# Three modulation sections of layer 1 computed inside layer 0's merge, with merge results over seven PSUM banks

## The chip, the cores and the metric

One Trainium2 chip, one of its cores. The metric is the device time of one execution in microseconds, as the median of several runs. Matrix products run on TensorE, elementwise work on VectorE, ScalarE and GpSimd, and SyncE (SP) issues the weight loads to the DMA queues. The engines run their own instruction lists and meet only at semaphores.

## The reference, cut to what matters

Two layers of a diffusion backbone over 256 latent and 256 context tokens of width 1024, in float32. Per layer:

```
mod  = silu(c) @ w_mod[l] + b_mod[l]          # 6 sections of 1024: sh_a sc_a gt_a sh_f sc_f gt_f
modc = silu(c_ctx) @ w_mod[l] + b_mod[l]
h, hc = modln(x, g_attn, sh_a, sc_a), modln(xc, g_attn, csh_a, csc_a)
y = merge_branches(conv, neighbourhood attention, window attention; gates = h @ w_in[...gates])
    # m = g_a*(y_a@w_a) + g_b*(y_b@w_b) + g_c*(y_c@w_c);  y = m @ w_o
x = x + gt_a * y
h2 = modln(x, g_ffn, sh_f, sc_f)
x = x + gt_f * hier_moe(h2)                   # 32 experts, top 1 group, top 2 experts in it
```

The modulation depends on `c` and `c_ctx` alone, so a section can be computed at any time before it is used. Sections are numbered in the order of `split`: in the kernel (1, 1) and (1, 0) are layer 1's attention scale and shift, (l, 5) is the gate on layer l's experts.

## The kernel before

**Weights come as one stream.** `weight_stream` (L128) writes out the order of all weight chunks, 1 MB each (a branch chunk 1 MB in three pieces). SP issues their loads in this order into a ring of six slots. The load of chunk j waits until chunk j - 6 is used up (`released`, L646): a modulation chunk when TensorE has multiplied it, a projection, gate or branch chunk when VectorE has made the last low part of it, an expert's chunk when the products with it are done. A few expert chunks go to buffers of their own (`load_spare`, `load_spare_up`), issued by SP between the others and each behind a wait of its own.

**A modulation section** is four chunks of the stream. `mod` (L954) is one chunk on TensorE: 8 float32 products with 32 stationary columns (`cond32`), which the hardware runs as 16 instructions in four column groups of the array, into one PSUM bank that a section's four chunks share. The first chunk of a section waits until the section before is taken out of the bank (`mod_out`, L958 and L959), except for the sections of `ROUTE_BANK` (L565), which have banks of their own. `mod_add` (L1935) on VectorE adds the bias and raises `mod_out`. `MODS` (L116) gives the order of sections, and counts on `mod_done` and `mod_out` go by it.

**Split products.** Projection, gate, branch and output weights are float32 products made of three passes: ScalarE rounds an eighth of a chunk to a high part (`split_w`, L1635), VectorE subtracts to get the low part (`split_w`, L2040), and TensorE multiplies high by high, high by low, low by high (`split_units`, L1018). ScalarE and VectorE run four eighths (`AHEAD`) in front of TensorE and reuse four buffers, so the split of an eighth waits until TensorE is done with the eighth four before it (`unit_read`, L580). `split_ahead` (L593) makes the last four eighths of one chunk and the first four of the next.

**Merge of a layer** (`merge`, L1179; `gates` on ScalarE L1700 and VectorE L2151): four times, three gate chunks and one branch chunk. Each gate chunk gives two results, each branch chunk six, of 128 x 512 in layer 0. Results go round the eight PSUM banks (`q % 8`); before a bank is written again, TensorE waits for ScalarE's sigmoid (`sig_ready`) or VectorE's product (`gated`) that read it. At the end the merged channels are split into `h_hi` and `h_lo` for the output projection (`out_proj`, L1218), whose results also go round the banks.

**From the projection to the experts of layer 0.** The order on TensorE stands at L1520 to L1541: `out_proj`, `ffn_columns` (turns the normalization's scale and shift into columns), the section (0, 5), `turn_h` (the normalized tokens turned), `route` (router logits), `turn_rows` of two tiles, the section (1, 1), `ranks`, `turn_rows` of the other two, the section (1, 0), and `experts`, which begins with `first_x` (L1333: the first expert rows picked by a one-hot product). In layer 1 the section (1, 5) stands ahead of `ranks`. VectorE's side: `ffn_norm` (L2006: statistics, copies of the columns, scaling, `mod_add` of (0, 5), columns applied), `route` (L2232: a chain of small selections that ends in `pick_ready`), `place` (L2338: slots; it holds one `mod_add` and ends in the one-hot rows, `sel_first`), `mod_add` of (1, 0), `rest_rows` (`th_lo`). ScalarE copies the turned rows to `th_hi` (L1766), which `first_x` waits for.

**Experts:** pairs of experts, each with gate, up and down chunks, 96 of 1 MB per layer, of which the ring holds one pair.

Of the kernel before, what the change touches and what calls it, by code (L numbers as in the profile page):

```python
# [20 lines left out]
KD = D // P  # L21
# [93 lines left out]
MOD_ROUTE = [[(0, 5), (1, 1), (1, 0)], [(1, 5)]]  # L115
MODS = [(0, 1), (0, 0)] + MOD_IN[0] + MOD_ROUTE[0] + MOD_IN[1] + MOD_ROUTE[1]  # L116
# [11 lines left out]
def weight_stream():  # L128
# [3 lines left out]
    for l in range(DEPTH):  # L132
# [4 lines left out]
        for n in range(4):  # L137
            out += [("gate", l, 3 * n + b) for b in range(3)] + [("branch", l, n)]
        out += [("wo", l, c) for c in range(4)]
        out += [("mod", k, 4 * sec + j) for k, sec in MOD_ROUTE[l] for j in range(4)]  # L140
# [145 lines left out]
def program(nc, t, out):  # L286
    ctx = ExitStack()
    with ctx:
# [276 lines left out]
        ROUTE_BANK = {(0, 5): 7, (1, 1): 7, (1, 0): 6, (1, 5): 7}  # L565

        def mod_bank(l, sec):

            return ROUTE_BANK.get((l, sec), MOD_BANK)

# [380 lines left out]
        def _(pe):  # L951
            mm, turn = nc.tensor.matmul, nc.tensor.transpose

            def mod(l, sec, j2):  # L954
# [3 lines left out]
                if n and j2 == 0 and (l, sec) not in ROUTE_BANK:  # L958
                    pe.wait_ge(mod_out, n)  # L959
# [8 lines left out]
            def turn_h(l):  # L968

                pe.wait_ge(f_col_ready, 2 * (l + 1))  # L970
                for tt in range(QT[l]):
# [3 lines left out]
                    for k in range(KD):  # L975
                        if l == 0 and tt == 2 and k == 6:
                            pe.wait_ge(mod_out, MOD_AT[(0, 5)] + 1)
# [6 lines left out]
            def ffn_columns(l):  # L984

                pe.wait_ge(upd_ready, 4 * (QT0[l] + QT[l]) - 6)
# [192 lines left out]
            def merge(l):  # L1179
                n = QN[l]  # L1180

                def bank(pair, r):

                    q = 12 * pair + r
                    if q >= 8:
                        pr, rr = divmod(q - 8, 12)
# [4 lines left out]
                    return banks[:, q % 8, 0:n]  # L1191

                for pair in range(4):
                    for b in range(3):
                        split_units(("gate", l, 3 * pair + b), [(bank(pair, 2 * b + half), half) for half in range(2)],
                                    chan_sides({0: n, 1: n}), gate_done)
                    if pair == 0:
# [20 lines left out]
            def out_proj(l):  # L1218

                for c in range(4):  # L1220
                    outs = []
                    for tt in range(QT[l]):
# [3 lines left out]
                        outs.append((banks[:, r % 8, 0:CW], tt))  # L1226
# [106 lines left out]
            def first_x(l):  # L1333
# [6 lines left out]
                for tt in range(nt):  # L1340
                    pe.wait_ge(th_hi_ready, QT0[l] + tt + 1)
                    pe.wait_ge(sel_first, QT0[l] + tt + 1)
                    for k in (0, 1, 2, 3, 4, 5, 7, 6):
                        for key in MOD_ROUTE[l][1 - l:]:
                            if tt == 0 and k == ROUTE_BANK[key]:
                                pe.wait_ge(mod_out, MOD_AT[key] + 1)
# [151 lines left out]
            for l in range(DEPTH):  # L1498
# [23 lines left out]

                ffn_columns(l)
                pe.wait_ge(upd_ready, 4 * (QT0[l] + QT[l]))
                if l == 0:
                    for j2 in range(4):
                        mod(0, 5, j2)
# [4 lines left out]
                for k, sec in MOD_ROUTE[l][1 - l:2 - l]:  # L1532
                    for j2 in range(4):
                        mod(k, sec, j2)
# [386 lines left out]
        def _(dve):  # L1921
# [84 lines left out]
            def ffn_norm(l):  # L2006
# [19 lines left out]
                if l == 0:  # L2026
                    mod_add(0, 5)
# [643 lines left out]
```

## Time and profile before

| | |
|---|---|
| runs | 1337.29, 1340.93, 1342.76 us |
| median | 1340.93 us |
| span of the profiled execution, first to last instruction | 1334.4 us |
| TensorE busy | 1211.1 us, 91% |
| VectorE busy | 645.5 us, 48% |
| ScalarE busy | 440.0 us, 33% |
| GpSimd busy | 167.2 us, 13% |
| read from and written to device memory | 330.53 MB, 28.86 MB |
| mean granted TensorE clock | 0.983 |

The profile comes from one execution. Its own total isn't listed apart from the span; the runs' times hold the launch as well. Times in a row are microseconds from the span's start unless marked ns. A timeline row gives start, length, engine, line of the kernel, operation, tiles written and read, shape, and how many instructions were put together; in brackets stands the idle time before it and what ended that. "issue" there means that no instruction in the trace released it. A length of a matmul is modelled: the next one often begins before it ends. Line 1030 is a projection or gate product, 964 a modulation product, 991 the columns, 980 the turning of the normalized tokens, 1264 to 1269 the ranks, 1347 and 1351 `first_x`, 1288 an expert's gate or up.

### The profile page before, as it was taken

Reading aid. Unit: us, or ns where it says so; the run is one execution under the profiler, and the core shown is the slowest. Engines: PE = TensorE matmul, PEld = TensorE weight load, DVE = VectorE, ACT = ScalarE, POOL = GpSimd, SP = SyncE. Lnnn points to the kernel's source line nnn. Section 1 sums busy time; section 2 is a strip of 40 time slices with the busy share of each in tenths; the row PEclk is TensorE's granted clock in tenths of the full one; section 3 lists DMA queues with packets and bytes.
Section 4 is the critical chain, followed back from the end, with each engine's and each line's share of the span. In section 5 each row is a group of like instructions: output and inputs, shape, how many; then the busy total and the mean of one; then the engine's idle time right before and its main releaser. Section 6 shows DMA issues by size and latency. Waiting matters only on the chain.

```text
span 1334.4 us, 22176 instructions
## 1 busy us (share of the span) xinstructions
PE 1211.1 (91%) x8966; PEld 926.1 (69%) x8966; DVE 645.5 (48%) x1503; ACT 440.0 (33%) x1049; POOL 167.2 (13%) x208
## 2 busy tenths in 40 slices
PE   5899987999999999899999879999999888889986
PEld 2787854788888967666666449875998865555652
DVE  1544786464345453422222185578767645324334
ACT  3533366533334351000010175356666610000001
POOL 1810000111010210100010221000111100000001
PEclk9899999999999999999999999999999889999998
DMA  9995145423323279999999996338664989999995
GB/s 354 315 354 172 64 140 188 148 95 95 95 95 127 96 266 418 364 404 412 415 378 386 398 253 156 117 123 278 194 187 133 361 327 418 419 416 414 385 374 190
DMA packets 131832, 351.15 MB, mean 263 GB/s; under 512 B 23054, under 2 KB 84726, under 8 KB 108561
## 3 DMA queue, kind: packets, MB, share of 16 engines
q1 hardware_dynamic: 118144, 317.69, 64.4%
q0 software_dynamic: 12304, 30.37, 6.8%
q10 hardware_dynamic: 1280, 1.66, 0.4%
q8 instruction: 73, 1.20, 0.4%
q14 instruction: 31, 0.25, 0.1%
HBM read 330.53 MB, written 28.86 MB: 269 GB/s over the span
## 4 chain that ended last, share of the span: by engine, by line
PE 80%; DVE 8%; DMA 4%; issue 4%; ACT 2%; POOL 1%; SPq 0%; DVEq 0%; ACTq 0%; POOLq 0%
PE banks L1030 34%; PE banks L1288 16%; PE banks L1302 8%; PE banks L1280 6%; PE banks L1211 4%; PE banks L964 3%; PE banks L1136 2%; PE banks L1151 2%; PE banks L1121 1%; DMA expert_rows<-arena,rows_u 1%; DMA ring<-in_w_in 1%; DMA ring<-in_w_mod 1%; DMA ring<-in_w_e_up 1%; DVE w_lo_r L2044 1%; DVE arena L2463 1%
## 5 line engine op out<-in xcount | busy, mean ns | idle before, releaser
L2044 DVE TENSOR_TENSOR w_lo_r<-ring,w_hi_r 128x256 fp32r<-128x256 f32 x480 | 223.0, 475 | 229.5 <-ACT w_hi_r L1643 228.3
L1643 ACT ACTIVATE w_hi_r<-ring 128x256 fp32r<-128x256 f32 x480 | 197.5, 416 | 302.7 <-PE banks L1030 255.3
L1288 PE MATMUL banks<-ring,arena 128*64 128x256 f32 x2016 | 230.9, 381 | 28.1 <-issue 14.1
L1030 PE MATMUL banks<-h_hi_r,w_hi_r 128*128 128x512 f32 (+1 forms) x640 | 221.0, 345 | 6.7 <-DVE h_lo_r L1990 6.5
L1288 PEld LDWEIGHTS banks<-ring,arena 128*64 128x64 f32 x2016 | 162.0, 137 | 86.6 <-issue 36.7
L1030 PE MATMUL banks<-h_lo_r,w_hi_r 128*128 128x512 f32 (+1 forms) x640 | 219.2, 343 | 0.0
L1030 PE MATMUL banks<-h_hi_r,w_lo_r 128*128 128x512 f32 (+1 forms) x640 | 219.1, 342 | 0.0
L1030 PEld LDWEIGHTS banks<-h_hi_r,w_hi_r 128*128 128x128 f32 x640 | 121.7, 190 | 23.7 <-ACT arena L1613 5.0
L1030 PEld LDWEIGHTS banks<-h_lo_r,w_hi_r 128*128 128x128 f32 x640 | 121.8, 190 | 13.8
L1030 PEld LDWEIGHTS banks<-h_hi_r,w_lo_r 128*128 128x128 f32 x640 | 121.6, 190 | 13.9
L1302 PE MATMUL banks<-ring,att 128*64 128x512 f32 x424 | 118.2, 601 | 13.9 <-DVE att L2448 7.4
L1780 ACT ACTIVATE arena<-banks 128x256 f32<-128x256 f32 x32 | 12.3, 384 | 284.7 <-PE banks L1288 284.6
L2441 DVE TENSOR_TENSOR arena<-arena,banks 128x256 f32<-128x256 f32 x32 | 13.5, 421 | 184.5 <-PE banks L1288 178.2
L1030 PE MATMUL banks<-w_hi_r,h_hi_r 128*128 128x256 f32 x320 | 92.9, 290 | 6.4 <-DVE w_lo_r L2044 4.8
L1030 PE MATMUL banks<-w_lo_r,h_hi_r 128*128 128x256 f32 x320 | 91.9, 287 | 0.0
L1030 PE MATMUL banks<-w_hi_r,h_lo_r 128*128 128x256 f32 x320 | 91.8, 287 | 0.0
L1302 PEld LDWEIGHTS banks<-ring,att 128*64 128x64 f32 x424 | 36.6, 137 | 72.5 <-issue 70.1
L1280 PE MATMUL banks<-att_r,h_hi_r 128*128 128x256 f32 x336 | 85.4, 293 | 0.0
L1280 PE MATMUL banks<-att_r,h_lo_r 128*128 128x256 f32 x336 | 81.2, 281 | 0.0
L904 POOL DMA_INDIRECT expert_rows<-arena,rows_u x30 | 29.5, 984 | 396.1 <-ACT arena L1789 167.9
L1280 PEld LDWEIGHTS banks<-att_r,h_hi_r 128*128 128x128 f32 x336 | 63.4, 189 | 16.7 <-issue 16.7
L964 PE MATMUL banks<-ring,cond 128*32 128x256 f32 x768 | 54.8, 419 | 16.7 <-DMA ring<-in_w_mod 15.4
(274 smaller groups left out, 1714.6 us busy)
## 6 DMA issues: line engine op xcount, KB each, us to landing
ring<-in_w_e_gate SPq DMA_DIRECT2D x64, 1024.0 KB, 9.7
ring<-in_w_e_up SPq DMA_DIRECT2D x62, 1024.0 KB, 9.0
ring<-in_w_e_down SPq DMA_DIRECT2D x53, 1024.0 KB, 11.4
ring<-in_w_mod SPq DMA_DIRECT2D x48, 1024.0 KB, 5.8
ring<-in_w_in SPq DMA_DIRECT2D x38, 1024.0 KB, 8.1
expert_rows<-att POOLq DMA_DIRECT2D x23, 512.0 KB, 20.3
ring<-in_w_o SPq DMA_DIRECT2D x8, 1024.0 KB, 5.2
ring<-in_w_branch SPq DMA_DIRECT2D x8, 640.0 KB, 4.6
```

The source lines that it names most:

```text
L904: pool.indirect_dma_start(out=yd, out_offset=bass.IndirectOffsetOnAxis(ap=rows_u[:, p:p + 1], axis=0), in_=y_sb[n % 2], in_offset=None, bo ...
L964: ins = mm(banks[32 * q:32 * q + 32, mod_bank(l, sec), 0:CW], cond32[:, 2 * j2 + k, :], w[:, k, q * CW:(q + 1) * CW], start=j2 == 0 and k ...
L1030: ins = mm(out_ap, a, b, start=k == 0 and p_ == 0, stop=k == KD - 1 and p_ == 2)
L1136: ins = turn(banks[:, 4 + b, q * P:(q + 1) * P], S[s % 3][:, b, q * P:(q + 1) * P], ident)
L1151: ins = mm(banks[HD * e:HD * e + HD, O_BANK, 0:2 * P], vals[:, t0 + q, v0:v0 + HD], PT[e][:, q, :], start=q == 0, stop=q == n - 1)
L1211: ins = mm(outs[half], wt, y, start=k == BRANCH[b][0] and p_ == 0, stop=k == BRANCH[b][-1] and p_ == 2)
L1280: ins = mm(out, h[:, tt, k * P:(k + 1) * P], picked[:, tt, :], start=tt == 0 and h is th_hi, stop=tt == QT[l] - 1 and h is th_lo)
L1288: ins = mm(banks[e * CAP:(e + 1) * CAP, bank, 0:DE], x[:, k, e * CAP:(e + 1) * CAP], w[:, k * DE:(k + 1) * DE], start=k == 0, stop=k == KD ...
L1302: ins = mm(banks[e * CAP:(e + 1) * CAP, Y_BANK + half, :], rows[:, k, e * CAP:(e + 1) * CAP], w[k][:, half * 512:half * 512 + 512], start= ...
L1643: fn(w_hi[:, u % AHEAD, :, :], chunk(key)[:, q * KU:(q + 1) * KU, :], ACT.Copy).then_inc(w_hi_ready, 1)
L2044: v.tensor_tensor(w_lo[:, u % AHEAD, :, :], chunk(key)[:, q * KU:(q + 1) * KU, :], w_hi[:, u % AHEAD, :, :].bitcast(F32), ALU.subtract).th ...
L2441: v.tensor_tensor(hid[n % 2], act_g[n % 2], banks[:, U_BANK, 0:DE], ALU.mult).then_inc(hid_ready, 1)
```

## The change

- The sections (1, 1), (1, 0) and (1, 5) leave the two routings. Chunk g of these twelve stands behind gate chunk g of layer 0's merge, in the stream and on TensorE. VectorE adds the first section behind the `split_ahead` of gate 4, the second behind that of gate 8, the third in the last branch chunk.
- Bank 7 is kept for modulation in layer 0's merge, so its results go round seven banks; the output projection of layer 0 uses the banks in the order of `WO_BANKS`, since others are free there.
- The section (0, 5) goes ahead of `ffn_columns`, into bank 6, which the projection leaves early. Its `mod_add` goes to the front of `ffn_norm`.
- The exception for sections in the routing falls: the first chunk of each section waits for `mod_out`.

```diff
-MOD_ROUTE = [[(0, 5), (1, 1), (1, 0)], [(1, 5)]]
-MODS = [(0, 1), (0, 0)] + MOD_IN[0] + MOD_ROUTE[0] + MOD_IN[1] + MOD_ROUTE[1]
+MOD_MERGE = [(1, 1), (1, 0), (1, 5)]
+MODS = [(0, 1), (0, 0)] + MOD_IN[0] + MOD_MERGE + [(0, 5)] + MOD_IN[1]
...
 def weight_stream():
         for n in range(4):
-            out += [("gate", l, 3 * n + b) for b in range(3)] + [("branch", l, n)]
+            for g in range(3 * n, 3 * n + 3):
+                out.append(("gate", l, g))
+                if l == 0:
+                    k, sec = MOD_MERGE[g // 4]
+                    out.append(("mod", k, 4 * sec + g % 4))
+            out.append(("branch", l, n))
         out += [("wo", l, c) for c in range(4)]
-        out += [("mod", k, 4 * sec + j) for k, sec in MOD_ROUTE[l] for j in range(4)]
+        if l == 0:
+            out += [("mod", 0, 4 * 5 + j) for j in range(4)]
...
-        ROUTE_BANK = {(0, 5): 7, (1, 1): 7, (1, 0): 6, (1, 5): 7}
+        ROUTE_MOD_BANK = 6
+        MERGE_BANKS = [7, 8]
+        WO_BANKS = [[6, 0, 1, 7, 2, 3, 4, 5], list(range(8))]
...
 def mod (TensorE)
-                if n and j2 == 0 and (l, sec) not in ROUTE_BANK:
+                if n and j2 == 0:
                     pe.wait_ge(mod_out, n)
...
 def merge (TensorE)
-                    if q >= 8:
-                        pr, rr = divmod(q - 8, 12)
+                    if q >= MERGE_BANKS[l]:
+                        pr, rr = divmod(q - MERGE_BANKS[l], 12)
...
-                    return banks[:, q % 8, 0:n]
+                    return banks[:, q % MERGE_BANKS[l], 0:n]
...
                         split_units(("gate", l, 3 * pair + b), [(bank(pair, 2 * b + half), half) for half in range(2)],
                                     chan_sides({0: n, 1: n}), gate_done)
+                        if l == 0:
+                            j = 3 * pair + b
+                            mod(*MOD_MERGE[j // 4], j % 4)
...
 the order on TensorE
                 out_proj(l)
+                if l == 0:
+                    pe.wait_ge(upd_ready, 8 + WO_BANKS[0].index(ROUTE_MOD_BANK) + 1)
+                    for j2 in range(4):
+                        mod(0, 5, j2)
                 ffn_columns(l)
                 pe.wait_ge(upd_ready, 4 * (QT0[l] + QT[l]))
-                if l == 0:
-                    for j2 in range(4):
-                        mod(0, 5, j2)
                 turn_h(l)
                 route(l)
                 if l == 0:
                     turn_rows((0, 1))
-                for k, sec in MOD_ROUTE[l][1 - l:2 - l]:
-                    for j2 in range(4):
-                        mod(k, sec, j2)
                 ranks(l)
                 if l == 0:
                     turn_rows((2, 3))
-                for k, sec in MOD_ROUTE[l][2 - l:]:
-                    for j2 in range(4):
-                        mod(k, sec, j2)
                 experts(l)
...
 VectorE
             def ffn_norm(l):
+                if l == 0:
+                    mod_add(0, 5)
                 dve.wait_ge(f_sq_done, 4 * (QT0[l] + nt))
...
             def gates(l):
                         split_ahead(split_w, ("gate", l, g), AFTER[("gate", l, g)])
+                        if l == 0 and g in (4, 8):
+                            mod_add(*MOD_MERGE[g // 4 - 1])
...
                 split_w(branch, 5)
+                if l == 0:
+                    mod_add(*MOD_MERGE[2])
                 product(0)
...
             def place(l, later):
-                    mod_add(*MOD_ROUTE[l][1 - l])
```

`first_x` no longer waits for `mod_out` and takes the banks in plain order; in `turn_h` the wait for (0, 5) moves from the third tile to the first, and `ffn_columns` waits for one more result of the projection.

## Rows read from the trace of the kernel before

**Rows 1.** The stage table: us, each engine's busy time and count, granted clock, DMA share, GB/s

```profile
243.00:417.20 174.20, 174.20 (x770) 144.27 (x770) 82.99 (x161) 70.47 (x162) 22.32 (x21) 1.00 0.29 91
...
508.80:765.00 256.20, 236.79 (x1892) 162.11 (x1892) 63.16 (x169) 22.95 (x34) 25.73 (x29) 1.00 0.99 396
```

**Rows 2.** Timeline of TensorE, one modulation chunk: start us, us, engine, line, operation, tiles, count

```profile
240.92 1.07 PE L964 MATMUL banks<-ring,cond 128*32 128x256 f32 x16
```

**Rows 3.** Timeline of TensorE, the end of gate chunk 4 and the start of the next

```profile
308.14 0.39 PE L1030 MATMUL banks<-h_hi_r,w_lo_r 128*128 128x512 f32 x1
308.37 0.39 PE L1030 MATMUL banks<-h_hi_r,w_hi_r 128*128 128x512 f32 x1
```

**Rows 4.** Timeline of TensorE, from the output projection to the columns

```profile
467.13 0.28 PE L1030 MATMUL banks<-w_lo_r,h_hi_r 128*128 128x256 f32 x1
467.34 0.36 PE L991 MATMUL banks<-consts,modr 128*32 128x2 f32 x11
```

**Rows 5.** Timelines of ScalarE and VectorE at the end of gate chunk 4

```profile
308.56 0.42 ACT L1643 ACTIVATE w_hi_r<-ring 128x256 fp32r<-128x256 f32 x1 [0.94 <-PE banks L1030]
...
309.02 0.43 DVE L2044 TENSOR_TENSOR w_lo_r<-ring,w_hi_r 128x256 fp32r<-128x256 f32 x1 [0.94 <-ACT w_hi_r L1643]
```

**Rows 6.** Timelines: a modulation sum on VectorE; TensorE in the projection's first chunk, with its wait

```profile
1076.40 0.42 DVE L1941 TENSOR_TENSOR modr<-banks,modr 128x256 f32<-128x256 f32 x1
...
425.34 0.53 PE L1030 MATMUL banks<-w_hi_r,h_hi_r 128*128 128x256 f32 x1 [2.27 <-DVE w_lo_r L2044]
```

**Rows 7.** Timeline of TensorE, routing of layer 0

```profile
469.33 3.20 PE L964 MATMUL banks<-ring,cond 128*32 128x256 f32 x54
...
474.47 3.84 PE L980 MATMUL banks<-consts,arena 128*128 128x128 f32 x32
...
488.06 4.73 PE L964 MATMUL banks<-ring,cond 128*32 128x256 f32 x64
...
492.72 0.49 PE L1264 MATMUL banks<-att,consts 128*128 128x128 f32 x2
...
496.40 3.66 PE L964 MATMUL banks<-ring,cond 128*32 128x256 f32 x64
...
499.99 4.02 PE L1347 MATMUL banks<-att_r,h_hi_r 128*128 128x256 f32 x32
```

**Rows 8.** Timelines of VectorE and ScalarE, routing of layer 0

```profile
471.16 1.93 DVE L2024 TENSOR_SCALAR arena<-X,stat 128x640 f32<-128x640 f32 x4
...
490.83 0.29 DVE L2273 TENSOR_TENSOR att<-att 128x128 f32<-128x128 f32 x1
...
498.52 1.15 ACT L1766 ACTIVATE h_hi_r<-banks 128x512 fp32r<-128x512 f32 x2
```

**Rows 9.** The table of stretches around the first expert loads of layer 0

```profile
484.00:490.00 6.00, 6.00 (x52) 4.67 (x55) 3.87 (x32) 3.26 (x7) 0.00 (x0) 0.74 0.02 3
...
490.00:512.50 22.50, 21.49 (x243) 17.34 (x237) 16.86 (x45) 8.91 (x19) 0.00 (x0) 0.99 0.96 383
```

**Rows 10.** Timeline of SP's queue, loads ahead of layer 0's experts, first and last

```profile
490.06 1.45 SPq L667 DMA_DIRECT2D ring<-in_w_mod  x2
...
501.46 0.45 SPq L732 DMA_DIRECT2D strip<-in_w_e_up  x1
```

**Rows 11.** Waits of TensorE in layer 0's experts: us in total, times, longest

```profile
PE banks L1288 <- issue: 8.2, 7, 3.1
```

**Rows 12.** Timeline of TensorE, the first expert rows of layer 1

```profile
1079.87 3.00 PE L1347 MATMUL banks<-att_r,h_hi_r 128*128 128x256 f32 x16 [2.61 <-DVE att_r L2325]
...
1082.67 2.75 PE L1351 MATMUL banks<-att_r,h_lo_r 128*128 128x256 f32 x16
```

**Rows 13.** Layer 1 ahead of its experts: SP's queue, first and last load, and the stretch

```profile
1073.30 1.62 SPq L703 DMA_DIRECT2D ring<-in_w_e_up  x2
...
1084.02 0.45 SPq L727 DMA_DIRECT2D arena<-in_w_e_down  x1
...
1073.00:1090.70 17.70, 13.53 (x127) 10.91 (x121) 10.12 (x41) 2.20 (x6) 1.18 (x2) 0.88 0.91 347
```

More of the change, by code:

```diff
@@ L564, in program @@
         ROW_BANKS = [(3, 0), (4, 5), (3, 0), (4, 5)]
-        ROUTE_BANK = {(0, 5): 7, (1, 1): 7, (1, 0): 6, (1, 5): 7}
+        ROUTE_MOD_BANK = 6
+        MERGE_BANKS = [7, 8]
+        WO_BANKS = [[6, 0, 1, 7, 2, 3, 4, 5], list(range(8))]
         def mod_bank(l, sec):
-            return ROUTE_BANK.get((l, sec), MOD_BANK)
+            return ROUTE_MOD_BANK if (l, sec) == (0, 5) else MOD_BANK
         def mod_chunks(l, s):
@@ L975, in turn_h @@
                     for k in range(KD):
-                        if l == 0 and tt == 2 and k == 6:
+                        if l == 0 and tt == 0 and k == ROUTE_MOD_BANK:
                             pe.wait_ge(mod_out, MOD_AT[(0, 5)] + 1)
@@ L984, in ffn_columns @@
             def ffn_columns(l):
-                pe.wait_ge(upd_ready, 4 * (QT0[l] + QT[l]) - 6)
+                pe.wait_ge(upd_ready, 4 * (QT0[l] + QT[l]) - 5)
                 for sec, bank in ((4, 0), (3, 1)):
@@ L1225, in out_proj @@
                             pe.wait_ge(upd_ready, 4 * QT0[l] + r - 7)
-                        outs.append((banks[:, r % 8, 0:CW], tt))
+                        outs.append((banks[:, WO_BANKS[l][r % 8], 0:CW], tt))
                     split_units(("wo", l, c), outs, val_sides, wo_done, (m_lo_ready, 8 * l) if c == 0 else None)
@@ L1342, in first_x @@
                     pe.wait_ge(sel_first, QT0[l] + tt + 1)
[L1343 to L1346, printed above, removed]
+                    for k in range(KD):
                         mm(banks[:, k, 0:SEQ], th_hi[:, tt, k * P:(k + 1) * P], picked[:, tt, :], start=tt == 0, stop=False)
@@ L1711, in gates @@
                             act.wait_ge(m_ready, 6 * l + 2 * (pair - 1) + r % 2 + 1)
-                        fn(sig[r][:, 0:n], banks[:, (12 * pair + r) % 8, 0:n], ACT.Sigmoid).then_inc(sig_ready, 1)
+                        fn(sig[r][:, 0:n], banks[:, (12 * pair + r) % MERGE_BANKS[l], 0:n], ACT.Sigmoid).then_inc(sig_ready, 1)
                     if pair < 3:
@@ L2025, in ffn_norm @@
                     ins.then_inc(f_x_dve, 1)
-                if l == 0:
-                    mod_add(0, 5)
                 dve.wait_ge(f_col_ready, 2 * (l + 1))
@@ L2175, in product @@
                         s = sig[r][:, 0:n]
-                        v.tensor_tensor(s, s, banks[:, (12 * pair + 6 + r) % 8, 0:n], ALU.mult).then_inc(gated, 1)
+                        v.tensor_tensor(s, s, banks[:, (12 * pair + 6 + r) % MERGE_BANKS[l], 0:n], ALU.mult).then_inc(gated, 1)
                     if pair == 3:
@@ L2228, in residual @@
                             dve.wait_ge(x_attn, 4 * QT0[l] + r - 3)
-                        v.tensor_tensor(upd[r % 4], banks[:, r % 8, 0:CW], gate_bc[tt // 2][:, c * CW:(c + 1) * CW],
+                        v.tensor_tensor(upd[r % 4], banks[:, WO_BANKS[l][r % 8], 0:CW], gate_bc[tt // 2][:, c * CW:(c + 1) * CW],
                                         ALU.mult).then_inc(upd_ready, 1)
@@ L2625, in _ @@
                 if l == 0:
-                    mod_add(*MOD_ROUTE[0][2])
                     rest_rows(0, range(4))
```

## The prediction, made before the changed kernel was run

> **What bounds the kernel now.** I read the stage table first: one row per stretch, busy time of each engine, granted clock, DMA share [rows 1]. In layer 0's merge (243.0 to 417.2) TensorE is busy 174.20 of 174.20 us at clock 1.00, and DMA is busy 29% of it: each TensorE instruction added there lengthens the program. In layer 0's experts (508.8 to 765.0) it is the other way round: DMA share 0.99 at 396 GB/s, TensorE 237 of 256 us. Next come the timelines of TensorE, VectorE and ScalarE between these two, layer 0's output projection and routing. There the modulation chunks are issued back to back, but what they stand before is released by VectorE's chain of small operations and ScalarE's copies. So the question is how much of the moved work was covered where it stood; where it goes there is no cover.
>
> **What moves.** Twelve chunks, (1,1), (1,0) and (1,5), go from the two routings into the merge, with their twelve 1 MB loads (SP issues them in stream order, so the expert loads behind them come up earlier); (0,5) only goes ahead of `ffn_columns`.
>
> **Twelve chunks in the merge.** A chunk is 16 matmul instructions, 1.07 us from the first's start to the last's modelled end [rows 2], and the next instruction starts some 0.07 us before such an end (below): 1.00 us. Entering it costs a little more: a matmul of the same tiling starts 0.23 us after the previous 128x512 one [rows 3], and one of the 32-column tiling started 0.07 us before the modelled end of the one ahead of it (467.13 + 0.28 against 467.34) [rows 4]; after a 128x512 one of 0.39 us that is 0.32 us, 0.09 more. 12 x 1.09 = **13.1 us**, all on the path. Bounds: 4 chunks in a row took 499.99 - 496.40 = 3.59 us [rows 7], so 12 x 0.90 = 10.8 below; above, if entry and exit each waited for the modelled end, 12 x 0.14 = 1.7 more, 14.8. I take 1.09 since that chunk stands alone between other tilings, as here.
>
> The Trainium skill speaks against this placement: "TensorEngine Tiling (Array Packing)", Key Properties, says that changing the tiling mode drains TensorE, and in the merge it now changes 24 times more. By that rule the sum would have the upper bound, 1.7 us more; the row, where the next tiling starts 0.07 us before the modelled end, agrees only in part [rows 4].
>
> **Two new waits.** `mod` now waits for `mod_out` ahead of each section (before, the route sections were exempt). The first chunk of (1,0) stands right behind gate 4, that of (1,5) right behind gate 8. The sum they wait for is added by VectorE only after `split_ahead` of the same gate, and its last split can start only when TensorE has finished that gate. The chain at the end of gate 4: last matmul from 308.14 to 308.53 [rows 3], ScalarE's split 308.56 to 308.98, VectorE's 309.02 to 309.45 [rows 5], the addition 0.42 us [rows 6]: to 309.87. Without a wait the chunk would start at 308.46, so 1.4 us idle, twice: **2.8 us**. Behind the waiting instruction stand that chunk and all later gates. Bounds: 0 (if the addition were earlier in VectorE's order, which the code excludes) and 2 x (1.4 + 1.07), when the clock falls with each, where 1.07 is the price of four chunks at the lower clock, 4.73 against 3.66 [rows 7].
>
> **The end of the merge.** The addition of (1,5) stands in VectorE's order before the last products. At that point VectorE's chain is what TensorE waits for, 2.27 us at 425.34 [rows 6], so its 0.42 us adds **0.4 us** (0 if the chain catches up). The seven banks add nothing: a result bank is wanted again seven outputs later, in the worst case (three of the next pair's gates) gate chunks after its product was read.
>
> **(0,5) ahead of the columns.** Before, these chunks covered the normalization's statistics. After, VectorE reaches its statistics only when (0,5) is added, and the columns end last: 467.34 + 3.59 (chunks) + 1.99 (columns: 467.34 to the chunks' start at 469.33) [rows 4, 7] = 472.9, with some 0.5 for the copies of the columns and a quarter of the scaling's 1.93 us [rows 8] about 473.9, against a start of the turning at 474.47 [rows 7]: 0.6 us gained.
>
> **Layer 0's routing without its chunks.** (1,1) ran from 488.06 to 492.79 and (1,0) from 496.40 to 500.06 [rows 7], 8.3 us of TensorE. But the first stood beside VectorE's selection, whose last step ends at 491.12 [rows 8]: the ranks, now at 492.72, can come 1.5 us sooner, with the 0.6 above 2.1. The second stood beside ScalarE's copies, which end at 499.67 [rows 8], and `first_x` waits for all of them: it starts at 499.67 - 2.1 = 497.6, not 499.99. So 2.4 us is gained of 8.3. What covers the ranks and `first_x` against a slower clock is gone too: without chunks to fill the waits, TensorE's level may fall to 1.2 GHz. In layer 1, where `first_x` stands behind a wait of 2.61 us, its 32 instructions take 1082.67 + 2.75 - 1079.87 = 5.55 us [rows 12], in layer 0 the first 32 take 4.02 [rows 7]: 1.5 us for one fall. Bounds -2.4 and +0.6 (two falls); I take one, as in layer 1, whose routing has the waits that layer 0's gets: **-0.9 us**.
>
> **Layer 0's expert loads.** DMA stood still between 484 and 490 (3 GB/s), since the ring was full of modulation, then moved 383 GB/s x 22.5 us = 8.6 MB until 512.5 [rows 9]. Issued in that time, from the two modulation loads at 490.06 to the one at 501.46, were 10 MB (two of modulation, six of the ring, one expert's down in two halves, one up: 10.5e6 bytes) [rows 10]. So 1.9e6 bytes were owed when the first expert slots came free at 512.5; at 396 GB/s that is 4.7 us. After, everything is loaded by then. But the queue then starts from rest: the 4% that is missing in the row of 490 to 512.5, 0.9 us [rows 9]. Gain **-3.8 us**. Bounds: 0, if TensorE's pace takes it up again, and -8.2, all the time that the gate and up matmuls wait there with no engine as releaser, which are the loads [rows 11].
>
> **Layer 1.** (1,5) stands beside VectorE's selection too, and what follows is released by VectorE's chain: only the addition (0.42 us at 1076.40) [rows 6] and some 0.1 us drop out of it. **-0.5 us**; +1.0 if the clock falls once more. The expert loads: issued from 1073.30 to 1084.02 are four ring loads and four halves of experts, 6.3e6 bytes; moved until 1090.7 are 347 x 17.7 = 6.1e6, half a million of them perhaps not these [rows 13]: at most 0.7e6 owed, 1.7 us, less the start from rest. I take 0, the bound is -1.7.
>
> **Sum.** 13.1 + 2.8 + 0.4 - 0.9 - 3.8 - 0.5 = **+11.1 us** on a span of 1334.4. The runs' median, 1340.93, lies 6.5 us above that span; what lies outside it isn't touched, so I add to the median: **1352.0 us**, +0.8%.
>
> **Rivals.** (B) *The moved loads were the bound.* Twelve loads of 1.05e6 bytes leave stretches that DMA seems to fill. If the expert stages started as much earlier, 12.6e6 bytes / 396 GB/s = 31.8 us would come back in place of 3.8: 1340.93 + 14.9 - 31.8 = 1324. For it: share 0.99. Against: the 6 us of standstill before 490 [rows 9]; the ring holds six chunks, so the loads can run ahead only until it is full, and the next depends on TensorE. It decides only if DMA was never at rest from the projection on. Chance 0.04. (C) *The lead is kept and grows.* All 8.2 us of waits for loads in layer 0's experts vanish, layer 1's 1.7 too, and no clock falls: 13.1 + 2.8 + 0.4 - 2.4 - 8.2 - 0.5 - 1.7 = +3.5, 1344.4. For it: TensorE and DMA are nearly equal there, 237 and 256 us. Against: with DMA that full, no more than the owed bytes can come back. 0.14. (D) *The clock pays too.* It falls behind both new waits and twice in the routing: 2 x 1.07 + 1.5 more, and no DMA gain: 1352.0 + 3.6 + 3.8 = 1359.4. For it: it did fall around the lesser activity at 484 to 490 (0.74) [rows 9]. Against: waits of about 1.4 us are shorter than that at 425.34. 0.11. (E) *The loads come late in the merge*, since the ring now holds three gates ahead, not five: 12 x 2.65 us at 396 GB/s, 1384. Against: the chunk is asked for more than two gates early, at a DMA share of 0.29. 0.01.
>
> **How the numbers follow.** The forecast has 0.70. What a measurement of this kernel can tell from no change is about 0.5%, 6.7 us. Slower than 1347.6: forecast and D and E, 0.82; within: C, 0.14; faster: B, 0.04. Range 1345 to 1359: it reaches into C and D; B, E and the ends of C and D are the 2 in 10 left out.
>
> **What would show it.** In the profile after: merge of layer 0 longer by about 16 us, with two waits of TensorE of 1.4 us behind gates 4 and 8 ended by VectorE's addition; `first_x` of layer 0 only about 2 us nearer to the projection's end; DMA at rest before the first expert's gate ends; waits for loads in layer 0's experts about 4 us less. It is wrong if the expert stage shortens by 10 us or more, or if the chunks cost under 0.9 us each.

## The result, and the profile after

| | before | after |
|---|---|---|
| median of the runs shown side by side | 1341.85 us | 1355.03 us |
| lowest and highest | 1337.29, 1345.89 us | 1352.21, 1358.87 us |
| ratio | | 1.0113, 95% interval 1.0089 to 1.0138 |
| span of the profiled execution | 1334.4 us | 1354.6 us |
| mean granted TensorE clock | 0.983 | 0.971 |

The changed kernel is 13.2 us slower by these medians, where 11.1 was forecast. The number came out well; its terms did not: three of them missed by 3 to 4 us, in both directions, so that the closeness is partly luck.

First the stage table of the kernel after, to be read beside [rows 1]: stretch, its length, busy time and count of TensorE, weight loads, VectorE, ScalarE, GpSimd, granted clock, DMA share, GB/s. The stretches are layer 0's merge, its projection, its routing, its experts, and layer 1's routing.

```profile
243.80:436.10 192.30, 189.70 (x964) 148.57 (x963) 85.28 (x165) 70.92 (x162) 23.45 (x22) 1.00 0.46 148
436.10:483.70 47.60, 46.28 (x388) 45.95 (x390) 24.11 (x53) 17.52 (x55) 10.74 (x14) 1.00 0.43 156
483.70:528.00 44.30, 35.68 (x371) 31.10 (x371) 25.11 (x89) 20.07 (x46) 3.50 (x6) 0.77 0.43 167
528.00:786.10 258.10, 236.01 (x1893) 161.54 (x1893) 64.45 (x170) 24.23 (x35) 27.22 (x31) 1.00 0.97 384
...
1078.70:1108.80 30.10, 17.98 (x209) 16.14 (x209) 16.76 (x64) 11.40 (x21) 2.56 (x4) 0.66 0.60 224
```

And the same view of the kernel before, for the stages that the rows ahead of the prediction left out:

```profile
417.20:467.40 50.20, 47.94 (x389) 47.60 (x391) 25.25 (x54) 17.50 (x55) 11.87 (x15) 0.97 0.43 148
467.40:508.80 41.40, 37.73 (x499) 28.64 (x498) 25.93 (x91) 20.07 (x46) 3.49 (x6) 0.96 0.78 300
...
1057.20:1087.00 29.80, 21.27 (x275) 17.07 (x274) 17.19 (x65) 11.40 (x21) 2.61 (x4) 0.77 0.79 292
```

Between the first products of the stages (the windows above are cut to one or two tenths), the merge is 17.9 us longer and the projection 2.4 us *shorter*, its clock 1.00 instead of 0.97. Layer 0's routing has lost 128 of its instructions on TensorE and is 2.9 us *longer*: its clock fell from 0.96 to 0.77. Ahead of the experts DMA is nearly at rest for 26 us, and they are 0.8 us shorter.

**The merge.** The timeline of TensorE around the first two moved chunks (start, length, engine, line, operation, tiles, shape, count), and the one behind gate 4, to be read beside [rows 2, 3]:

```profile
254.62 0.39 PE L1038 MATMUL banks<-h_hi_r,w_lo_r 128*128 128x512 f32 x1
254.94 1.07 PE L972 MATMUL banks<-ring,cond 128*32 128x256 f32 x16
255.94 0.50 PE L1038 MATMUL banks<-h_hi_r,w_hi_r 128*128 128x512 f32 x1
256.29 0.40 PE L1038 MATMUL banks<-h_lo_r,w_hi_r 128*128 128x512 f32 x1
...
267.09 1.07 PE L972 MATMUL banks<-ring,cond 128*32 128x256 f32 x16
...
315.78 1.07 PE L972 MATMUL banks<-ring,cond 128*32 128x256 f32 x16 [1.30 <-DVE modr L1944]
```

Chunk to chunk is 267.09 - 254.94 = 12.15 us. The chunk itself is 1.00 from its start to the next product's, as forecast. But the block of 48 gate products behind it takes 267.09 - 255.94 = 11.15 us, where a block between two others took 10.88 (a branch chunk of the kernel before, from 275.73 to 286.61). Of these 0.27 us, 0.09 are the way into the next chunk, which was forecast; the other 0.18 were not: the block's first product is 0.35 us instead of 0.23 ahead of the second, and the next few are 0.01 us slower each. The waits of TensorE in the merge and the projection (us in total, times, longest) name the two new ones, of 1.3 us each, where 1.4 was forecast:

```profile
PE banks L972 <- DVE modr L1944: 2.6, 2, 1.3
PE banks L1038 <- DVE w_lo_r L2047: 1.3, 1, 1.3
```

The second row is the wait in the projection's first chunk. Before it was 2.27 us [rows 6]; now a chunk stands behind gate 11, which gives VectorE's chain time.

**Routing of layer 0.** The stage table cut where the clock changes, then the timeline, to be read beside [rows 7]:

```profile
483.70:502.00 18.30, 15.53 (x263) 11.93 (x263) 8.33 (x24) 8.72 (x22) 3.50 (x6) 1.00 0.95 372
502.00:522.40 20.40, 15.54 (x72) 14.74 (x71) 15.11 (x60) 9.66 (x19) 0.00 (x0) 0.50 0.07 29
522.40:528.00 5.60, 4.61 (x40) 4.43 (x40) 1.67 (x6) 1.69 (x5) 0.00 (x0) 1.00 0.01 3
```

```profile
483.65 3.66 PE L972 MATMUL banks<-ring,cond 128*32 128x256 f32 x64
...
506.88 0.80 PE L1275 MATMUL banks<-att,consts 128*128 128x128 f32 x2 [2.45 <-DVE att L2280]
...
510.31 3.65 PE L1267 MATMUL banks<-consts,arena 128*128 128x128 f32 x16
516.38 6.76 PE L1355 MATMUL banks<-att_r,h_hi_r 128*128 128x256 f32 x32 [2.41 <-ACT h_hi_r L1769]
522.98 4.00 PE L1359 MATMUL banks<-att_r,h_lo_r 128*128 128x256 f32 x32
527.97 1.30 PE L1299 MATMUL banks<-ring,arena 128*64 128x256 f32 x10 [0.99 <-DVE arena L2430]
```

The last row is the first gate of the experts. In the kernel before it is this one:

```profile
508.78 0.44 PE L1288 MATMUL banks<-ring,arena 128*64 128x256 f32 x2 [1.01 <-DVE arena L2424]
```

From 502.0 to 522.4 us TensorE runs at 0.50, the lower of its two levels (1.2 GHz), around waits of 2.45 and 2.41 us in which the moved chunks used to stand. The first 32 instructions of `first_x` take 6.76 us, against 4.02 [rows 7].

**Experts of layer 0.** The start of the stage in the stage table of the kernel before:

```profile
508.80:513.00 4.20, 4.20 (x40) 3.37 (x42) 2.65 (x8) 1.20 (x2) 0.00 (x0) 1.00 0.99 401
513.00:531.00 18.00, 15.77 (x137) 12.29 (x134) 2.65 (x5) 0.38 (x1) 0.00 (x0) 1.00 1.02 420
```

The same stretches of the kernel after:

```profile
528.00:532.20 4.20, 4.20 (x40) 3.40 (x42) 2.65 (x8) 1.19 (x2) 0.00 (x0) 1.00 0.00 0
532.20:550.20 18.00, 17.33 (x148) 13.04 (x146) 3.34 (x6) 0.39 (x1) 0.00 (x0) 1.00 0.97 381
```

The waits of TensorE without a releaser in the gates and ups of the first 57 us, before:

```profile
PE banks L1288 <- issue: 5.4, 3, 3.1
```

And after:

```profile
PE banks L1299 <- issue: 4.4, 2, 2.5
```

SP's queue, the first two loads of the stage, before:

```profile
512.48 0.85 SPq L703 DMA_DIRECT2D ring<-in_w_e_up  x2
515.94 0.81 SPq L703 DMA_DIRECT2D ring<-in_w_e_down  x2
```

And after:

```profile
531.68 0.80 SPq L711 DMA_DIRECT2D ring<-in_w_e_up  x2
535.13 0.80 SPq L711 DMA_DIRECT2D ring<-in_w_e_down  x2
```

DMA is at rest until the first slot comes free, as forecast. But the waits for loads shrink by 1.0 us, not by 3.8, and over the whole stage they are 8.6 us, against 8.2 in [rows 11]. The loads are issued 3.7 and 7.2 us behind the first gate in both kernels: each waits for a slot that TensorE frees, and the owed bytes had not held TensorE up to there.

### The profile page after: what moved, and what is told of

The parts are those of the page before. It is cut to its first block, busy times and chain, and to the rows that moved or that the text cites. A ratio compares the mean times of both kernels' runs of the same rounds, so it can differ in the third digit from the quotient of the medians.

```text
span 1354.6 us, 22180 instructions
## 1 busy us (share of the span) xinstructions
PE 1221.3 (90%) x8966; PEld 932.2 (69%) x8966; DVE 645.5 (48%) x1503; ACT 440.6 (33%) x1049; POOL 166.5 (12%) x208
## 4 chain that ended last, share of the span: by engine, by line
PE 80%; DVE 10%; issue 4%; DMA 4%; ACT 2%; POOL 0%; SPq 0%; DVEq 0%; ACTq 0%; POOLq 0%
PE banks L1038 34%; PE banks L1299 16%; PE banks L1313 8%; PE banks L1291 6%; PE banks L1222 4%; PE banks L972 3%; DMA ring<-in_w_mod 2%; PE banks L1144 2%; PE banks L1159 2%; PE banks L1129 1%; DMA expert_rows<-arena,rows_u 1%; DVE w_lo_r L2047 1%; PE banks L1355 1%; DVE arena L2469 1%; DVE att L2133 1%
```

## The experiments

Theory: a moved chunk costs 1.27 us in the merge since the tiling changes there and back; in the old places the chunks cost nothing, and kept TensorE's clock up. Rivals: the seven banks, the loads, or the chains of the other engines. All profiles in one table, in us, one execution each. A stage ends with the modelled end of its last product (at the end of the merge 0.2 us behind the projection's first), a routing with the first gate, the last column with TensorE's last instruction. "Projection 0" is layer 0's output projection, "to layer 1" the stretch behind layer 0's experts:

| | merge 0 | projection 0 | to the first gate 0 | gates and ups 0 | to layer 1 | routing 1 | from the first gate 1 | ratio (95%) |
|---|---|---|---|---|---|---|---|---|
| before | 174.4 | 50.1 | 41.4 | 250.5 | 32.8 | 29.7 | 236.3 | |
| after | 192.3 | 47.6 | 44.3 | 249.7 | 35.6 | 30.0 | 234.6 | 1.0113 |
| e1 | 189.6 | 47.7 | 44.2 | 251.8 | 32.4 | 30.1 | 236.3 | 1.0104 (1.0064 to 1.0143) |
| e2 | 174.4 | 50.1 | 46.7 | 249.6 | 34.6 | 30.1 | 234.5 | 1.0036 (1.0011 to 1.0062) |
| e3 | 174.4 | 50.0 | 42.8 | 251.3 | 34.5 | 28.6 | 237.5 | 1.0015 (0.9996 to 1.0035) |
| e4 | 186.9 | 47.3 | 44.6 | 249.3 | 36.8 | 30.0 | 237.3 | 1.0070 (1.0044 to 1.0096) |
| e5 | 192.3 | 47.7 | 41.1 | 251.2 | 34.3 | 30.1 | 236.4 | 1.0099 (1.0069 to 1.0130) |
| e6 | 174.4 | 48.6 | 38.3 | 251.0 | 36.9 | 27.0 | 237.9 | 0.9981 (0.9963 to 0.9999) |
| e7 | 174.4 | 48.6 | 38.3 | 254.2 | 32.7 | 28.4 | 237.2 | 0.9970 (0.9955 to 0.9985) |
| e8 | 185.5 | 47.7 | 44.5 | 249.9 | 35.0 | 30.1 | 234.2 | one run, 1348.76 us |

Read down the columns: the merge repeats to 0.1 us; the stretch behind layer 0's experts scatters from 32.4 to 36.8 in the kernels that are the same there (e6 and e7 have fills in it), the expert stages by 3 to 5 us. Each ratio is to runs of the kernel before of the same set; medians of different sets are not compared.

**e1: the additions ahead of the splits.**

```diff
+                        if l == 0 and g in (4, 8):
+                            mod_add(*MOD_MERGE[g // 4 - 1])
                         split_ahead(split_w, ("gate", l, g), AFTER[("gate", l, g)])
-                        if l == 0 and g in (4, 8):
-                            mod_add(*MOD_MERGE[g // 4 - 1])
```

> The changed kernel, with VectorE's additions of (1, 1) and (1, 0) ahead of the splits of gates 4 and 8 instead of behind them. Theory (the two waits of 1.30 us behind gates 4 and 8 end with the addition, and nothing else stands close behind): both waits vanish, layer 0's merge takes 192.3 - 2.6 = 189.7 us, the whole kernel 2.6 us less than the changed one. Rival (the splits, now 0.42 us later, become what TensorE waits for): new waits for the low parts at the same places, merge between 190.5 and 192.3 us.

The merge took 189.6 us, 2.7 less, and the timeline has no wait behind gate 4:

```profile
313.69 1.07 PE L972 MATMUL banks<-ring,cond 128*32 128x256 f32 x16
```

The waits were the addition's alone, and cost what they showed. In the ratio (1.0104 against 1.0113) 0.2% can't be told apart.

**e2: without the three sections.** Their chunks are out of the stream, of TensorE's and of VectorE's order.

```diff
-MODS = [(0, 1), (0, 0)] + MOD_IN[0] + MOD_MERGE + [(0, 5)] + MOD_IN[1]
+MODS = [(0, 1), (0, 0)] + MOD_IN[0] + [(0, 5)] + MOD_IN[1]
...
-                if l == 0:
-                    k, sec = MOD_MERGE[g // 4]
-                    out.append(("mod", k, 4 * sec + g % 4))
...
-                        if l == 0:
-                            j = 3 * pair + b
-                            mod(*MOD_MERGE[j // 4], j % 4)
```

> The changed kernel without the sections (1, 1), (1, 0) and (1, 5): neither their loads nor their products nor their additions are there, so layer 1's attention shift and scale and its last gate are the bias alone. Theory (in the merge everything of a chunk is on the path, elsewhere next to nothing): layer 0's merge back to 174.4 us, that is 17.9 less; the wait at the projection's first chunk is 2.3 us again, with a fall of the clock, since no chunk behind gate 11 lets VectorE catch up (projection about 50, not 47.6); routing 44 and experts 258 us as in the changed kernel. Sum about 15.5 us under the changed kernel, 0 to 4 under the one before. Rival (their loads held up the experts, or the chunks in the routing were on the path there): 10 us or more under the kernel before.

This run says most. A kernel that does 12 chunks less and loads 12.6 MB less is not faster than the one before (the theory had 0 to 4 us), but 0.36% slower. Merge and projection are those of before, to 0.1 us; what got longer is the routing, 46.7 us against 41.4. Its timeline shows longer waits where the chunks stood, and the lower clock behind them:

```profile
494.39 0.79 PE L1271 MATMUL banks<-att,consts 128*128 128x128 f32 x2 [3.60 <-DVE att L2272]
...
503.89 5.56 PE L1351 MATMUL banks<-att_r,h_hi_r 128*128 128x256 f32 x32 [2.72 <-ACT h_hi_r L1765]
```

The 44 us that were expected are passed by a wait of 1.51 us in the columns, ended by nothing in the trace (last section), and by the turning of the tokens, which takes 5.88 us here and 3.81 in the changed kernel. On balance neither the loads nor the products cost anything in the old place: without them no time comes back. The rival of the loads falls.

**e3: banks and (0, 5) alone.** The kernel before with this and nothing else (the lines for the readers of the banks and for the addition of (0, 5) and its waits as in the change):

```diff
-        ROUTE_BANK = {(0, 5): 7, (1, 1): 7, (1, 0): 6, (1, 5): 7}
+        ROUTE_BANK = {(0, 5): 6, (1, 1): 7, (1, 0): 6, (1, 5): 7}
+        MERGE_BANKS = [7, 8]
+        WO_BANKS = [[6, 0, 1, 7, 2, 3, 4, 5], list(range(8))]
...
+                if l == 0:
+                    pe.wait_ge(upd_ready, 8 + WO_BANKS[0].index(6) + 1)
+                    for j2 in range(4):
+                        mod(0, 5, j2)
                 ffn_columns(l)
                 pe.wait_ge(upd_ready, 4 * (QT0[l] + QT[l]))
-                if l == 0:
-                    for j2 in range(4):
-                        mod(0, 5, j2)
```

> The kernel before with only the seven banks, the projection's order of banks and (0, 5) ahead of the columns; the three sections stay in the two routings. Theory (banks are free, the move of (0, 5) gains 0.6 us, the time of the change lies in the merge): merge 174.2 us, projection 50 us with a wait of 2.3 us, first gate of layer 0's experts 0.6 us nearer to the projection's end (40.8 in place of 41.4), the kernel within 1 us of the one before. Rival (seven banks make TensorE wait for the reader of a bank): merge 176 us or more, and part of the 17.9 us is theirs.

Merge 174.4, projection 50.0: the seven banks are free. The 0.6 us of (0, 5) did not come here (in the changed kernel they did: the turning starts 6.5 us behind the projection, before 7.1); the routing is 1.4 longer, since a wait of 1.76 us, ended by nothing in the trace, now falls into the columns, and TensorE's turning behind them starts later. (More on that wait in the last section.)

```profile
470.25 1.97 PE L993 MATMUL banks<-consts,modr 128*32 128x2 f32 x118
473.97 0.41 PE L993 MATMUL banks<-consts,modr 128*32 128x2 f32 x10 [1.76 <-issue]
```

**e4: two chunks behind every second gate.**

```diff
-                        if l == 0:
-                            j = 3 * pair + b
-                            mod(*MOD_MERGE[j // 4], j % 4)
+                        j = 3 * pair + b
+                        if l == 0 and j % 2:
+                            mod(*MOD_MERGE[j // 4], j % 4 - 1)
+                            mod(*MOD_MERGE[j // 4], j % 4)
```

> The changed kernel with two chunks behind every second gate in place of one behind each, in the stream as well. Theory (a chunk is 1.00 us of products and, where it stands alone, 0.22 us for entering and leaving the other tiling; gate and chunk took 12.15 us against 10.93): six entries less are 1.3 us, and the first chunk of (1, 0) and of (1, 5) stand one gate later, behind the addition, so the waits of 2.6 us vanish too: merge 188.4 us, 3.9 us less than the changed kernel. Rival (entering is free, a chunk is 1.22 us of products): merge 189.7 us, only the waits gone. Second rival (two loads in a row come late in a ring of six): new waits for loads behind the odd gates.

The merge took 186.9 us, 1.5 less than expected and 2.8 less than the first rival, and no wait for a load came up (second rival). A pair is 1.87 us from its start to the next gate product's:

```profile
266.14 1.93 PE L972 MATMUL banks<-ring,cond 128*32 128x256 f32 x32
268.01 0.50 PE L1038 MATMUL banks<-h_hi_r,w_hi_r 128*128 128x512 f32 x1
```

So the second chunk costs 1.87 - 1.00 = 0.87 us, and a lone one, 0.87 for its products and 0.40 for the way in and out: (192.3 - 2.6 - 174.4) / 12 = 1.27 in the changed kernel, (186.9 - 174.4) / 6 = 2.09 = 2 x 0.87 + 0.35 here. (The expectation had 1.00 and 0.22.)

**e5: the waits of layer 0's routing filled.** In the changed kernel, `fill(7, 6)` stands ahead of `turn_h`, `fill(6, 6)` ahead of the logits' second step, `fill(6, 14)` ahead of `ranks`, `fill(7, 8)` ahead of the turned rows of the last two tiles, `fill(6, 14)` ahead of `first_x`:

```diff
+            def fill(bank, n):
+                for _ in range(n):
+                    turn(banks[:, bank, 256:384], ident, ident)
```

> The changed kernel with idle turnings of the identity (128 x 128, into a bank that nobody reads) on TensorE ahead of its waits in layer 0's routing: 6 ahead of the turning of the tokens, 6 ahead of the second step of the logits, 14 ahead of the ranks, 8 ahead of the second two tiles of turned rows, 14 ahead of the first expert rows, some 0.12 us each. Theory (without chunks in its waits TensorE falls to the lower clock there, and this is why the routing is 2.9 us longer than before and not 0.9 shorter): granted clock 0.95 or more in the routing (0.77 in the changed kernel), projection's end to the first gate 40 to 41.5 us in place of 44.25, the kernel about 3 us faster than the changed one. Rival (the chains of VectorE and ScalarE set the time, the clock only shows it): 44 us or more, at any clock.

The stage table's row for that routing, and four rows of its timeline:

```profile
484.30:525.40 41.10, 35.75 (x417) 31.04 (x417) 25.07 (x89) 20.02 (x46) 3.53 (x6) 0.96 0.46 181
```

```profile
507.33 0.49 PE L1281 MATMUL banks<-att,consts 128*128 128x128 f32 x2 [2.07 <-DVE att L2289]
...
516.56 4.07 PE L1361 MATMUL banks<-att_r,h_hi_r 128*128 128x256 f32 x32 [1.41 <-ACT h_hi_r L1778]
520.47 3.96 PE L1365 MATMUL banks<-att_r,h_lo_r 128*128 128x256 f32 x32
525.42 0.87 PE L1305 MATMUL banks<-ring,arena 128*64 128x256 f32 x6 [1.00 <-DVE arena L2439]
```

48 useless instructions make the routing 3.2 us shorter (41.1; the four kernels with the same routing and no fills, the changed one, e1, e4 and e8, have 44.2 to 44.6) at a clock of 0.96. The ranks start where they did, 507.33 - 484.30 = 23.0 us behind the projection; the gain is that `first_x` is back at 4.07 us, and the first gate stands 525.42 - 516.56 = 8.9 us behind its start, not 527.97 - 516.38 = 11.6. From the ranks to `first_x` it is 9.2 us, hardly less than 9.5: there the 8 turnings ahead of the turned rows take up what the clock gives. So the rival falls for this stage. In the whole kernel 3 us can't be told apart: the ratio is 1.0099, against 1.0113 with intervals that overlap.

**e6 and e7: the kernel before, its waits filled.** e6 has the fills of e5's kind in the projections' first chunk, in both routings and ahead of `own_sums`; e7 has more of them there and two more places in the stretch behind layer 0's experts (e6 left out e7's `fill(7, 10)` and `fill(1, 12)`). What e7 adds to the kernel before, beside `fill`:

```diff
+                    if q == AHEAD and key[0] == "wo" and key[2] == 0:
+                        pe.wait_ge(gated, 24 * key[1] + 21)
+                        fill(4, (17, 15)[key[1]])
...
+                fill(6, (5, 14)[l])
                 pe.wait_ge(lgT_out, l + 1)
...
+                if l == 0:
+                    fill(1, 26)
                 pe.wait_ge(own_t_ready, l + 1)
...
+                            fill(7, 10)
...
+                fill(6, (0, 20)[l])
                 first_x(l)
...
+                        if tt == 2:
+                            pe.wait_ge(y_gated, 3)
+                            fill(1, 12)
                         turn_xn(1, tt, range(KD))
...
+                fill(7, (0, 17)[l])
                 turn_h(l)
```

> The kernel before with idle turnings of the identity on TensorE ahead of its longest waits: 15 and 13 inside the first chunk of the two output projections, 5 ahead of the second step of layer 0's logits, 16, 11 and 17 in layer 1's routing ahead of the turning of the tokens, of the second step of the logits and of the first expert rows, 18 ahead of the sums behind layer 0's experts. Theory (what those waits cost beyond themselves is the lower clock behind them): projection of layer 0 48.5 us in place of 50.1, layer 1's first gate 3 to 4 us nearer to the end of its projection (29.7 us before), layer 1's projection 1.4 us shorter; sum 5 to 7 us, ratio 0.995 to 0.996. Rival (the chains of the other engines set the time, the turnings only delay what comes behind them): same time or up to 2 us slower.

> The kernel before with more idle turnings of the identity than in the run before it (e6): 17 and 15 in the projections, 5 in layer 0's routing, 17, 14 and 20 in layer 1's, 26 ahead of the sums behind layer 0's experts, 10 more ahead of the fourth of these sums, 12 ahead of the third tile turned for layer 1. Theory (what is left above the shortest stages is the clock: e6 had the routings and projections short, but two falls of the clock behind layer 0's experts, where its stretch took 36.9 us against 32.8 before): that stretch at 33 us, the others as in e6, 3 us less than e6, ratio 0.994 to 0.997. Rival (the scatter of that stretch, 32.4 to 36.9 us over eight profiles, is that of gathered rows that VectorE waits for): 34 us or more with the clock at 1.00, ratio as e6, 0.998.

e6 shortened the projections by 1.5 us each, as expected (layer 1's output projection from 27.9 to 26.5), and layer 1's routing by 2.8, where 3 to 4 were expected (its stage row below); layer 0's routing, which got 5 turnings, by 3.1. But 4.1 of these 8.9 us went in that profile behind layer 0's experts (36.9 us), filled as it was, and the ratio is 0.9981, where 0.995 to 0.996 was expected. e7 has 32.7 us there (the second fence shows most of it: 1.00 in it) and comes to 0.9970, faster than both kernels of this case. That its fills brought that stretch back is not shown: without any fills it took 32.8 us in the kernel before and 32.4 in e1. Nor are the two ratios told apart. Layer 1's routing, 28.4 us, is 1.4 longer than in e6, and the gates and ups of layer 0, 254.2 us, are the longest of all profiles.

```profile
1057.60:1084.60 27.00, 21.13 (x319) 17.67 (x318) 17.09 (x65) 11.30 (x21) 2.63 (x4) 1.00 0.83 317
```

```profile
764.70:791.90 27.20, 23.49 (x114) 14.90 (x113) 19.87 (x36) 17.38 (x32) 9.20 (x14) 1.00 1.07 300
```

**e8: other instructions in the chunks' places.** e2 with `fill(7, 8)` behind each gate of layer 0.

> The kernel without the three sections (e2) with 8 idle turnings of the identity (128 x 128, the tiling of the gate products) behind each gate chunk of layer 0's merge, where the changed kernel has its modulation chunk. 15 such turnings took 1.80 us and 6 took 0.87, so one more is 0.10. Theory (of the 1.27 us that a lone modulation chunk costs, 0.87 are its products and 0.40 the change of tiling there and back): without a change of tiling 12 x 8 x 0.10 = 9.9 us at most, merge 184.3 us, and the block of 48 products behind the turnings takes 11.04 us, as behind a branch chunk. Rival (any foreign instructions between the gate products cost the 0.40): merge 188 to 189 us, the block behind takes 11.2 us, as behind a modulation chunk.

```profile
254.38 1.03 PE L962 MATMUL banks<-consts 128*128 128x128 f32 x8
255.17 0.48 PE L1041 MATMUL banks<-h_hi_r,w_hi_r 128*128 128x512 f32 x1
255.49 0.40 PE L1041 MATMUL banks<-h_lo_r,w_hi_r 128*128 128x512 f32 x1
...
266.18 0.38 PE L962 MATMUL banks<-consts 128*128 128x128 f32 x2
```

The merge took 185.5 us, near the theory (184.3) and not the rival's 188. The block behind took 266.18 - 255.17 = 11.01 us, close to the theory's 11.04. But the theory took that for the length behind a branch chunk, and there the kernel before had 10.88: the turnings slow the block behind them too. So the price is split: a group of turnings, in the tiling of the gate products, cost 11.1 / 12 - 8 x 0.10 = 0.12 us beyond its own time, nearly all of it in the block behind (11.01 against 10.88, its first product 0.32 us ahead of the second); the modulation chunk 0.40. The difference, 0.28, is what the change of tiling can account for (the two also differ in what they read and in their width; that was not separated). Most of it lies at the chunk's two ends: 0.09 ahead of it, and 1.00 - 0.87 = 0.13 between its products and the next.

## Why the prediction was right in sum and wrong in its terms

| Term | forecast | measured |
|---|---|---|
| twelve chunks | +13.1 | +15.2 (12 x 1.27) |
| two new waits | +2.8 | +2.6 (e1: 2.7) |
| end of the merge, projection | +0.4 | -2.4 |
| layer 0's routing | -0.9 | +2.9 |
| layer 0's expert loads | -3.8 | -0.8, within the scatter |
| layer 1's routing | -0.5 | +0.3 |
| sum | +11.1 | +17.8 |

The measured terms, from one profile each, add up to 17.8 us; the ratio's interval, 0.0089 to 0.0138 of 1341.85 or 12 to 18.5 us, holds it near its upper end. With them the forecast would have been 1340.93 + 17.8 = 1358.7, at the edge of the range. That it came as near as 1352.0 to 1355.03 is partly luck: the misses went both ways, and medians of four runs have a scatter of their own (the kernel before had 1341.85 us in this set of runs, 1339.40, 1337.50 and 1339.17 in the three later ones). The 6.5 us between the profile and the median were not all outside the span, either: in the four runs after, time and span differ by 1.8 to 1.9 us, so most of the 6.5 was a profile of a run faster than the median.

**Right:** that in the merge everything is on the path; the two waits, with their place, size and releaser; the banks; DMA's rest ahead of the experts; and that rival B (the loads were the bound) does not hold.

**The chunk, mis-sized by 0.18 us.** Entry and exit came as [rows 3, 4] had them: the chunk starts 0.32 us behind the last gate product, and the gates go on 0.07 us before its modelled end. What I had no row for was the block behind, which is slower at its start: 0.12 us at its first product, the rest in the next ones. So even the upper bound, 14.8, was passed. Most of that is no matter of tiling: behind the turnings of e8 the block is 0.13 us slower too. By the rule of the Trainium skill ("TensorEngine Tiling (Array Packing)", Key Properties: a change of the tiling mode drains TensorE) that bound was the term, and it was nearer; but the rows show no wait for the modelled end, and the loss that was missed sits behind it.

**The projection, with the wrong sign.** I added the last addition to VectorE's chain and did not see that a chunk behind gate 11 gives this chain its 1.3 us, in a place where TensorE waits for it anyway. The wait shrank from 2.27 to 1.32 us and the clock no longer fell: 50.1 against 47.6. e2 and e3, without that chunk, have 50.1 and 50.0; e8, with turnings there, has 47.7. So one chunk of twelve gives back 2.4 us, more than it costs.

**The routing, where the step failed.** Its chains were read rightly: the ranks start 506.88 - 483.65 = 23.2 us behind the projection, before 492.72 - 467.34 = 25.4, so 2.2 us sooner, where 2.1 was forecast. What failed is "one fall, 1.5 us". The clock stayed at 0.50 for 20.4 us, through the ranks, the turned rows and `first_x`; ranks and turned rows took 7.1 us instead of 3.8, `first_x` 10.6 instead of 7.8. On the path that is 5.0 us in place of the 1.5: `first_x` starts 516.38 - 506.88 = 9.5 us behind the ranks instead of 7.3, since the ranks and the turned rows run at half the clock (the ranks 510.31 - 506.88 = 3.4 us instead of 1.8) and ScalarE's copies wait for them, and the first gate 11.6 us behind that instead of 8.8 [rows 7]. In e1, e4 and e8 the lower clock falls on other parts of the routing (mean 0.77 to 0.85), and the length is the same within 0.4 us. The chunks had filled the waits that bring this about, as e5 shows with other work in these waits, and I had counted them as covered work, when they were themselves the cover. My rival D had a second fall here, at 1.5 us each, and falls behind the waits of the merge, which did not come (clock 1.00).

**The expert loads, mis-sized by 3.** By the bytes 4.7 us were owed, and after the change everything was loaded when the experts began. But the lead was not kept: DMA rests until the first slot comes free (0 GB/s for 3.7 us) and then again between the slots (381 GB/s in the next 18 us, against 420), so the waits shrink from 5.4 to 4.4 us in the first 57. I had taken off 0.9 us for the start and nothing for what follows. The lower bound of that term, 0, "if TensorE's pace takes it up again", was the better value. Over the whole stage, the six profiles that enter it with DMA at rest have 249.3 to 251.8 us, the other four 250.5 to 254.2: a gain of about 1 us, not told from the scatter.

**Layer 1's routing, mis-sized by 0.8.** Its clock fell further without its four chunks, 0.66 against 0.77, and +0.3 lies between the forecast and the bound that I gave for this.

## What to carry to other kernels

Before moving work out of a place where it seems to be covered, ask what it covers: here eight chunks in the waits of a chain delayed it by about 1.6 us (2.2 less the 0.6 of (0, 5)), and without them the lower clock cost 5. Work that is put among other products costs its own time plus an entry, 0.40 us here, so put it in groups, and put it where a wait ends the group. A lead of loads is worth something only where there are buffers to go on with: here one of 4.7 us gave about 1 us back.

## What the runs showed of the hardware that I had not expected

- Useless work can be worth its time: with 48 idle turnings the routing was 3.2 us shorter, and with fills in its long waits the kernel before was 0.3% faster (0.9955 to 0.9985).
- One instruction waits at the same number in three kernels. Counted in the traces, the 2843rd matrix product of TensorE waits, with no releaser, 0.95 us in the kernel before, 1.51 in e2 and 1.76 in e3. In the first it is a modulation product, in the others one of the 128 short instructions of the columns. In the other kernels no such wait over 0.3 us stands near that number. e6 and e7 show the same at number 4980, again in the columns (1.52 and 2.00 us). But the number and the columns are not enough: in e8 number 2843 is one of the columns' too, and in the changed kernel, e1, e4 and e5 number 4980, all without such a wait. The cause is open. A late fetch of instructions would be one, but no run tried that. The Trainium skill ("Runtime: NRT & Kernel Launch", Instruction fetch mechanics) has instructions fetched ahead in blocks of 256 and calls the cost of crossing from one to the next mostly hidden; if this is such a fetch, these waits are not.

The two rows of the same instruction, of the kernel before and of e2:

```profile
473.49 1.05 PE L964 MATMUL banks<-ring,cond 128*32 128x256 f32 x10 [0.95 <-issue]
```

```profile
474.42 0.41 PE L997 MATMUL banks<-consts,modr 128*32 128x2 f32 x10 [1.51 <-issue]
```
